# A two-block network on one core: convolutions, norms and the last residual put in other places

**Profiler page.** How to read it: one execution, slowest core, us unless ns; L and a number is a source line. 1 busy time by engine, 2 the same in 40 slices (tenths; PEclk the granted TensorE clock), 3 DMA queues, 4 the chain that set the end, 5 groups by cost and what they waited for, 6 DMA issues and landing times.

```text
span 1963.7 us, 26272 instructions
## 1 busy us (share of the span) xinstructions
PE 1898.9 (97%) x9362; PEld 1565.1 (80%) x9362; DVE 1013.5 (52%) x1639; ACT 1084.8 (55%) x1510; POOL 258.7 (13%) x302
## 2 busy tenths in 40 slices
PE   7999989999999999999989999999999989999996
PEld 6887778877888888878878888888788868888885
DVE  5466655445514132448888877688633263133134
ACT  7555565534433333454578997788564554344342
POOL 0100001100111111111111111111111101111110
PEclk9999989999999999989999999999999989999998
DMA  7854448852888898959777768867879859988884
GB/s 232 182 118 115 122 119 191 199 125 76 207 193 195 192 193 190 198 131 213 175 169 185 175 163 214 203 170 172 218 177 194 182 111 206 194 192 193 194 173 107
DMA packets 94345, 341.56 MB, mean 174 GB/s; under 512 B 10488, under 2 KB 10488, under 8 KB 93984
## 3 DMA queue, kind: packets, MB, share of 16 engines
q0 software_dynamic: 42912, 155.21, 43.8%
q1 hardware_dynamic: 46800, 169.14, 29.5%
q10 hardware_dynamic: 4528, 15.81, 2.2%
HBM read 335.85 MB, written 4.28 MB: 173 GB/s over the span
## 4 chain that ended last, share of the span: by engine, by line
PE 81%; DVE 11%; ACT 3%; DVEq 2%; DMA 2%; issue 2%; ACTq 0%; SPq 0%
PE bank L383 21%; PE bank L384 21%; PE bank L385 21%; DVE ssum L2014 5%; PE bank L492 2%; PE bank L494 2%; PE bank L493 2%; PE work L461 1%; PE work L509 1%; DVE xt L2048 1%; PE bank L398 1%; PE bank L400 1%; PE bank L399 1%; DMA wl<-in_weights 1%; PE work L759 1%
## 5 line engine op out<-in xcount | busy, mean ns | idle before, releaser
L933 ACT ACTIVATE wh<-raw 128x1024 fp32r<-128x1024 f32 x298 | 315.2, 1058 | 603.6 <-PE bank L385 543.8
L383 PE MATMUL bank<-XAh,wh 128*128 128x512 f32 x1408 | 556.2, 395 | 13.3 <-DVE XAl L1542 9.8
L385 PE MATMUL bank<-XAh,wl 128*128 128x512 f32 x1408 | 549.9, 391 | 0.0
L384 PE MATMUL bank<-XAl,wh 128*128 128x512 f32 x1408 | 549.6, 390 | 0.0
L913 POOL DMA_DIRECT2D wl<-in_weights x298 | 258.5, 867 | 1672.1 <-ACT wl L934 1635.6
L383 PEld LDWEIGHTS bank<-XAh,wh 128*128 128x128 f32 x1408 | 265.3, 188 | 72.0 <-issue 15.7
L934 ACT ACTIVATE wl<-raw 128x1024 fp32r<-128x1024 f32 x298 | 310.8, 1043 | 0.0
L385 PEld LDWEIGHTS bank<-XAh,wl 128*128 128x128 f32 x1408 | 265.3, 188 | 56.3
L384 PEld LDWEIGHTS bank<-XAl,wh 128*128 128x128 f32 x1408 | 265.5, 189 | 54.2 <-issue 0.7
L383 PE MATMUL bank<-XBh,wh 128*128 128x512 f32 x720 | 282.2, 392 | 0.4 <-DVE wl L1489 0.4
L385 PE MATMUL bank<-XBh,wl 128*128 128x512 f32 x720 | 280.6, 390 | 0.0
(11 more groups left out here) (343 smaller groups left out, 2093.5 us busy)
## 6 DMA issues: line engine op xcount, KB each, us to landing
raw<-in_weights SPq DMA_DIRECT2D x294, 512.0 KB, 6.7
wl<-in_weights POOLq DMA_DIRECT2D x290, 512.0 KB, 7.9
arena<-scratch ACTq DMA_DIRECT2D x20, 512.0 KB, 5.4
wraw<-in_weights SPq DMA_DIRECT2D x12, 512.0 KB, 7.5
raw<-in_weights SPq DMA_DIRECT2D x8, 384.0 KB, 4.1
wl<-in_weights POOLq DMA_DIRECT2D x8, 384.0 KB, 5.9
h<-in_xT SPq DMA_DIRECT2D x4, 512.0 KB, 8.0
spill<-cst ACTq DMA_DIRECT2D x8, 256.0 KB, 6.8
```

Of the source, the lines that this page charges most:

```text
L383: mm(bank[s][:, 0:w], hi, tile(X[0], k, w), start=(n == 0), stop=False)
L384: mm(bank[s][:, 0:w], hi, tile(X[1], k, w), start=False, stop=False)
L385: last = mm(bank[s][:, 0:w], lo, tile(X[0], k, w), start=False, stop=(n == len(kts) - 1))
L933: act_(wh[j % 4][:, :], raw[a % 2][:, :], ACT.Copy)
```

**Starting point.**

| | before |
|---|---|
| median of 3 runs | 1965.12 us |
| the profiled execution | 1965.54 us, span 1963.7 us |
| TensorE / VectorE / ScalarE busy | 97% / 52% / 55% |
| TensorE busy, 240 to 260 us (granted clock 0.83) | 16.01 of 20 us |
| TensorE busy, 260 to 282 us (0.99) | 15.86 of 22 us |
| TensorE / VectorE busy, 985 to 1015 us (1.00) | 24.88 / 26.62 of 30 us |
| TensorE / VectorE busy, 1200 to 1260 us (1.00) | 60.00 / 38.49 of 60 us |
| TensorE busy, 1575 to 1605 us (0.89, then 1.00) | 26.66 of 30 us |
| TensorE busy, 1940 to 1964 us (0.65) | 8.08 of 24 us |

**Task.**

```python
def causal_depthwise_conv(u, w, b): ...          # 31 taps in one branch, 4 taps ahead of the SSD
def second_block(x, ...):
    h = rms_norm(x, mix_pre_g)
    proj = h @ w_in
    ...
    conv_out = conformer_conv_branch(u_glu, ...)   # depthwise, 31 taps, layer norm, pointwise
    ssm_out = ssd_branch(z, xbc, dt_raw, ...)      # 4-tap convolution, 8 groups of 4 heads
    mixed = (g_conv * conv_out + g_ssm * ssm_out) @ w_out
    x = x + rms_norm(mixed, mix_post_g)
    h = rms_norm(x, ffn_pre_g)
    gt, up = jnp.split(h @ w_gate_up, 2, axis=-1)
    f = (jax.nn.silu(gt) * up) @ w_down
    return x + rms_norm(f, ffn_post_g)
```

**Modification.** Five things are done. (1) In the first block, the SiLU of the recurrence's gate goes ahead of the memory loop on ScalarE, and VectorE takes a softmax normalisation and the memory tiles in another order. (2) The last of the first SSD group's four convolutions is done in slot 3 instead of 4, and two of the 64 depthwise parts leave the slots ahead of it for group 5, which had 4 + 3 ahead of its own work and now has 4 + 5. (3) At the second FFN three strips run abreast on the arriving tiles instead of two, the norm's sums and its spread go into the fourth strip, and three of its strips get their low part from VectorE. (4) For 5 of 8 tiles the last residual is added by TensorE (two identity products into a PSUM bank), and ScalarE copies the sum out. (5) The stores are of one tile each, in another order.

```diff
-LOCAL = [AT["xo"] + n for n in range(4, 8)]
+LOCAL = [AT["xo"] + n for n in range(4, 8)] + [AT["gu0"] + n for n in range(4, 7)]
+BY_PE = 5
...
+                        if between:
+                            between()
                         pe.wait_ge(sq_done, done)
...
-                    strip_pair(AT["gu0"], XA, tiles_from("ffn"))
-                    for n in range(2, 2 * nt):
+                    strips_abreast(AT["gu0"], 3, XA, tiles_from("ffn"))
+                    strip_part(AT["gu0"] + 3, XA, range(2), first=True)
+                    norm_cols(NORM["ffn"])
+                    strip_part(AT["gu0"] + 3, XA, range(2, 5))
+                    norm_spread(NORM["ffn"], 4)
+                    strip_part(AT["gu0"] + 3, XA, range(5, KT), last=True)
+                    for n in range(4, 2 * nt):
                         strip(AT["gu0"] + n, XA)
-                        if n == 2:
-                            norm_cols(NORM["ffn"])
-                        elif n == 3:
-                            norm_spread(NORM["ffn"], 4)
...
-            norm_cols(NORM["ffpost"], SQN["ffpost"] + KT)
+            sums = [work[0], work[1], bank[0], bank[1], bank[2]]
+            def old_residual(n):
...
+                mm(sums[n][:, :], ident, tile(h, n), start=True, stop=False)
+            norm_cols(NORM["ffpost"], SQN["ffpost"] + KT, between=lambda: old_residual(0))
+            old_residual(1)
             norm_spread(NORM["ffpost"], 5)
+            for n in range(BY_PE):
+                if n > 1:
+                    old_residual(n)
+                pe.wait_ge(sem("out_x"), n + 1)
+                mm(sums[n][:, :], ident, tile(acc, n), start=False, stop=True).then_inc(sem("out_sum"), 1)
...
-            parts = [(0, 2), (2, 2), (4, 2), (6, 1), (7, 1)]
...
+            for n in (0, 1, 2, 5, 3, 6, 4, 7):
...
+            act.wait_ge(sem("gg_raw"), HG)
+            for t in range(HG):
+                act_(tile(hgg, t), tile(hgg, t), ACT.Silu).then_inc(sem("gg_s"), 1)
+            out_sums(HG - 1)
...
-                if s == 1:
-                    act.wait_ge(sem("gg_raw"), HG)
-                    for t in range(HG):
-                        act_(tile(hgg, t), tile(hgg, t), ACT.Silu).then_inc(sem("gg_s"), 1)
...
+            for n in range(BY_PE):
+                act.wait_ge(sem("out_sum"), n + 1)
+                act_(tile(h, n), sums[n][:, :], ACT.Copy)
+                act.drain().then_inc(sem("result_pe"), 1)
...
-                    if t == HG - 1 and l > 5:
-                        for n in range(3 * l - 18, 3 * l - 15):
+                    if t == HG - 1 and l == 6:
+                        for n in range(4):
                             mem_sum(n)
...
+                if t == HG - 1:
+                    fox_normalise(t - 1, 2)
                 gather(t, LEVELS - 1)
-                if t == HG - 1:
-                    sub_direct(AT["mem"])
...
-                if t:
+                if 0 < t < HG - 1:
                     fox_normalise(t - 1, 2)
                 fox_strips(t, 8)
                 fox_strips(t, 9)
                 if t == HG - 1:
+                    sub_direct(AT["mem"])
                     for n in range(2):
                         mem_low(n)
...
-                    for n in range(2, 6):
+                    for n in range(2, KT):
                         mem_low(n)
...
-            for n in range(6, KT):
-                mem_low(n)
             sub_direct(AT["mem"] + 2)
-            for n in range(6, KT):
+            for n in range(4, KT):
                 mem_sum(n)
...
-            dw_slots = {(-1, k): 1 for k in range(6)}
+            dw_slots = {(-1, k): 1 for k in range(4)}
...
-            dw_ahead = {(5, 0): 4, (5, 2): 3}
+            dw_ahead = {(5, 0): 4, (5, 2): 5}
...
-                    if g + 1 < GROUPS and (k < 3 or k == 4):
+                    if g + 1 < GROUPS and (k < 3 or k == (3 if g < 0 else 4)):
                         convolve(g + 1, min(k, 3))
...
+            sub_local(AT["gu0"] + 4)
             cols_recip(NORM["ffn"])
+            sub_local(AT["gu0"] + 5)
...
-            for n in range(KT + 1):
+            for n in range(BY_PE):
+                STT(tile(acc, n), tile(acc, n), V("ffpost_g", n), r[:, :], ALU.mult, ALU.mult)
+                dve.drain().then_inc(sem("out_x"), 1)
+            for n in range(BY_PE, KT + 1):
                 if n < KT:
                     STT(xt[:, n % 2, :], tile(acc, n), V("ffpost_g", n), r[:, :], ALU.mult, ALU.mult)
```

More of the change, by code:

```diff
@@ L402, in strip_part, with strips_abreast @@
                     ins.then_inc(strip_done, 1)
-            def strip_pair(j, X, xn):
-                for n in (j, j + 1):
+            def strips_abreast(j, count, X, xn):
+                for n in range(j, j + count):
                     low_ready(n)
@@ L410, in strip_pair @@
                     pe.wait_ge(x_ready, xn[k] + 1)
-                    for s in (j % 4, (j + 1) % 4):
+                    for s in [n % 4 for n in range(j, j + count)]:
                         hi, lo = wh[s][:, k * P:(k + 1) * P], wl[s][:, k * P:(k + 1) * P]
@@ L434, in norm, with norm_cols @@
                 mm(w[:, :], ones, ssum[:, :], start=True, stop=True).then_inc(wk_done[b], 1)
-            def norm_cols(k, done=None, total=None):
+            def norm_cols(k, done=None, total=None, between=None):
                 w = work_bank(("norm", k), 3)
@@ L708, in _ @@
             norm_cols(NORM["pre"], total=fsum)
-            strip_pair(AT["dt"], XA, tiles_from("pre"))
+            strips_abreast(AT["dt"], 2, XA, tiles_from("pre"))
             for n in range(1, 2 * KT):
@@ L843, in _ @@
                     strip(AT[f"down{c}"] + n, XB, kts=range(nt), xn=tiles_from(f"g{c}", nt) if n == 0 else None)
-            norm_cols(NORM["ffpost"], SQN["ffpost"] + KT)
-            norm_spread(NORM["ffpost"], 5)
+            sums = [work[0], work[1], bank[0], bank[1], bank[2]]
+            def old_residual(n):
+                if n > 1:
+                    pe.wait_ge(bank_free[n - 2], sum(j % 4 == n - 2 for j in range(NS)))
+                elif used[n]:
+                    pe.wait_ge(wk_free[n], used[n])
+                mm(sums[n][:, :], ident, tile(h, n), start=True, stop=False)
+            norm_cols(NORM["ffpost"], SQN["ffpost"] + KT, between=lambda: old_residual(0))
+            old_residual(1)
+            norm_spread(NORM["ffpost"], 5)
+            for n in range(BY_PE):
+                if n > 1:
+                    old_residual(n)
+                pe.wait_ge(sem("out_x"), n + 1)
+                mm(sums[n][:, :], ident, tile(acc, n), start=False, stop=True).then_inc(sem("out_sum"), 1)
         @block.sync
@@ L898, in _, with store @@
                 load(j)
-            parts = [(0, 2), (2, 2), (4, 2), (6, 1), (7, 1)]
[L900 to L903, removed]
+            def store(n):
+                sp.dma_start(outT[:, n * S:(n + 1) * S], tile(h, n)).then_inc(sem("stored"), 16)
+            for n in (0, 1, 2, 5, 3, 6, 4, 7):
+                if n < BY_PE:
+                    sp.wait_ge(sem("result_pe"), n + 1)
+                else:
+                    sp.wait_ge(sem("result"), n - BY_PE + 1)
+                store(n)
+            sp.wait_ge(sem("stored"), 16 * KT)
         @block.gpsimd
@@ L1156, in _ @@
                 if s == 0:
-                    out_sums(HG - 1)
                     root(NORM["mem"], dst=memrstd, w=NMEM)
@@ L2285, in _, with gated @@
             for c, nt in enumerate(CHUNK2):
[L2286 to L2301, removed]
+                def gated(u, i):
+                    j, x = AT[f"gu{c}"] + u, xt[:, u // 2, :]
+                    ps = taken(j, i)
+                    leave(TTop(x, ps[:, :], rstd[:, :], ALU.mult), j)
+                    dve.drain().then_inc(sem("ff_g"), 1)
+                    dve.wait_ge(sem("ff_s"), i * 2 + (k + u // 2 + 1))
+                    TTop(x, x, sq[:, u // 2, :], ALU.mult)
+                    dve.drain()
+                    TTop(x, x, rstd[:, :], ALU.mult)
+                    dve.drain()
+                    ps = taken(j + 1, i)
+                    leave(TTop(x, x, ps[:, :], ALU.mult), j + 1)
+                    dve.drain()
+                    split(x, XB, i * 2 + u // 2)
+                    dve.drain()
+                if c == 0:
+                    for i in range(nt // 2):
+                        for u in (0, 2):
+                            gated(u, i)
+                            if (i, u) == (0, 0):
+                                sub_local(AT["gu0"] + 6)
+                else:
+                    with dve.Fori(0, nt // 2) as i:
+                        for u in (0, 2):
+                            gated(u, i)
                 k += nt
@@ L2318, in _ @@
             r = wait_full(dve, ("spread", NORM["ffpost"]))
-            for n in range(KT + 1):
+            for n in range(BY_PE):
+                STT(tile(acc, n), tile(acc, n), V("ffpost_g", n), r[:, :], ALU.mult, ALU.mult)
```

(4 more changed lines are left out.)

**Outcome.** Faster: a run takes 0.89% less time than it did.

The changed kernel took 1947.69 us in the median of 4 runs (1944.54 to 1950.16), the kernel before 1965.01 us, now with a fourth run (1963.64 to 1966.58). The ratio is 0.9911, with a 95% interval of 0.989 to 0.9931: 17.3 us less. The profiled execution, 1945.30 us with a span of 1943.5 us, is one of the two shorter ones of the four (1944.54 and 1945.30 us; the other two took 1950.09 and 1950.16 us); it is 20.2 us shorter than the profiled execution of before.

A forecast was written before the change was run, and what follows sets the result against it. TensorE, busy 97% of the span, was taken to bound the kernel, so gains lie only where it stands. The terms 3 + 4.5 - 1 + 4.3 + 2 gave 12.8 us, so 1952.5 us, range 1947 to 1958.

The forecast's parts named there:

- five terms: Across the kernel: first block 3 us, first SSD group 4.5, group 5 minus 1, FFN start 4.3, tail 2 us gained.
- the first block's: End of recurrence and start of memory strips: 3 us gained of 7.7 us of waits for the normalisation and a weight.
- the cost in the sixth SSD group: Group 5, where the 6.3 us of moved depthwise parts go: 1 us subtracted from the gain.
- The other three: First SSD group 4.5 us, start of the second FFN 4.3 us and tail 2 us, all gained.
- A discount without a row behind it: First block: only 3 of 7.7 us counted, as the SiLUs now stand in front of other ScalarE work.
- the gain: First SSD group: waits of 2.8 and 2.3 us; two parts of 3 us each leave VectorE, 4.5 us gained.
- the one that said that VectorE idles in the sixth group: Group 5: the 6.3 us go where TensorE has out-projection strips and VectorE idles, so only 1 us is subtracted.
- FFN start: Second FFN: third strip fills gaps between tiles, fifth strip starts near 1600.5 instead of 1605 us, 4.3 us gained.
- Tail: End of kernel: VectorE takes about 8.8 us, TensorE's fp32 sums reach about 1959, copy and stores follow: 2 us gained.

**Why the prediction held in its time and missed in its terms.**

The time foreseen was 1952.5 us with a range from 1947 to 1958 us, a gain of 12.8 us; 1947.69 us was measured, faster as forecast and at the lower edge of the range. Of the five terms, two were wrong by a factor of about three: the first block's (3 us foreseen, 9.0 measured) and the cost in the sixth SSD group (1 us foreseen, 3.6 measured). The other three were nearer. That the time lies in the range is in part luck: the two misses work against each other, and two of the four runs, 1944.5 and 1945.3 us, lie below the range.

**The main cause of the gain is the first block's passage from the recurrence to the memory strips, and it was put at a third.** The prediction counted 3 us there: it saw waits of 3.9 us for a softmax normalisation and 3.8 us for a memory weight, and took more than half off, because the SiLUs would stand in front of other ScalarE work. (Of the 3.9 us only the stop of 3.4 us stands in this place; the other 0.5 us are still there after the change.) The trace shows 9.0 us between the first norm and the first spread of the memory loop. With that part of the change alone put into the kernel before, the time fell from 1963.5 to 1952.3 us, and that stretch of its trace by 9.3 us. Three things were missed.

- The clock behind the stops. VectorE did the softmax normalisation after three sums, a gather and a weight subtraction; TensorE stood 3.36 us for it, and the granted clock was 0.66 over 246 to 256 us, where the stop ends and the work goes on. Six turns took 1.54 us and now take 0.82; over the passage the clock cost 2.35 us. Behind the weight's stop of 3.84 us it cost another 1.2 us. The table of the time before showed the clock of the first stretch, 0.83 over 20 us, and the sum did not use it.
- A memory tile's wait of 1.5 us that went with VectorE's new order. With that order alone the kernel took 1957.2 us against 1963.5, 6.3 us less, though the stop had cost 3.4 us and one of 1.4 us took its place: the stops give 2.0 us, the clock 2.35 and the tile 1.5, together 5.9 of the 6.4 us by which the stretch is shorter in its trace.
- ScalarE's idle time. ScalarE had 5.5 us idle ahead of the memory loop's turned tiles, and the SiLUs with their table load fill 3.5 us of that. With the SiLUs alone moved, the weight's wait fell from 3.8 to 0.7 us, and the kernel took 1960.6 us against 1963.5; a DMA wait of 1.8 us, and lower clocks behind that one and behind a tile's wait of 2.1 us, took back part of it. A discount without a row behind it was the failing step. "ScalarE: Activation LUTs" of the Trainium skill, in its section on what a table load costs, measures about 1283 ns for the load; the trace agrees, 1.28 us each.

**SSD: the gain was right, the cost was too small.** Two of the 64 parts of the depthwise convolution went from ahead of the first SSD group to the sixth. The prediction had 4.5 us gained in the first group and 1 us lost in the sixth. The profile of the changed kernel shows 4.2 us gained from the end of the first block's work to the second group, and 3.6 us lost by the seventh. The failing step is the one that said that VectorE idles in the sixth group. It had 38.5 us of work in 60 us on average, but behind the place of the parts it idled only 2.40 and 0.98 us, waiting for TensorE. The two parts are 6.3 us of work; they used that up, and the chain behind them ends in the products that TensorE waits for. Its stop there went from 1.45 us to 3.68 us in the changed kernel's trace, and it was 4.93 and 7.75 us in the traces of two kernels with the same SSD. The differences are those of a ScalarE wait for a DMA early in the group, 0, 1.16 and 3.96 us. With three parts in the group, a wait of 3.6 us there left TensorE's stop at 1.4 to 1.5 us. From the second group's turns to the seventh's, the kernels with three parts there need 257.2 to 257.5 us in five traces and those with five parts 260.9, 263.4 and 265.0 us. With the two parts put back, the first group stood 5.7 us again, and the kernel took 0.9921 of the time before, which the intervals do not tell from the 0.9911 of the changed one. So the earlier slot of the convolution frees nothing by itself in that trace, and moving the parts gains about what it loses, or less.

**FFN start: the schedule was right, the clock was left out.** 4.3 us were foreseen, by running three strips on the arriving tiles and starting the fifth strip sooner (the times given for that, 1605 and 1600.5 us, differ by 4.5 us). From the first tile to the fifth strip it is 25.2 us instead of 30.0, 4.8 us; in the changed kernel with the old start put back it was 29.8 us. Another 1.3 us came after the fifth strip, as the kernel before ran at 0.66 of the clock over 1605 to 1610 us behind its stop of 1.8 us and the changed one has no stop there. With the old start in the changed kernel the stop came back and the low clock did not, so the 1.3 us are not a sure part of the gain.

**Tail: 2 us foreseen, 2.9 us measured.** At the end TensorE adds the last residual for five of eight tiles, by ten fp32 products. They were reckoned between the two clocks; they ran at the higher one, 0.86 us each. Two of them fill the two 0.7 us gaps of the last norm. With those two put after the spread, the granted clock fell to 0.81, the spread took 2.05 instead of 1.05 us, the first product 0.5 us longer, and the tail was 18.2 instead of 16.7 us. So 1.5 us of the 2.9 come from the clock. The other 1.4 us go with VectorE's shorter row of scalings and additions, 9.2 instead of 11.8 us up to the last addition; the stores, now of one tile each, were not tried alone.

The five terms as measured sum to 18.6 us of the 20.2 us of the profiled pair; the rest is 0.9 us of input loads and 0.7 us ahead of the SSD. The medians show 17.3 us. The changed kernel's runs lie at 1944.5 to 1945.3 and 1950.1 to 1950.2 us. The sixth group's stop differs by 4 us between traces and could account for that, but the two longer runs have no trace, and it stays open.

**What to carry to other kernels.**

A stop of TensorE costs its length and what the granted clock may lose behind it, here 2.35 us behind one of 3.4 us and nothing behind one of 1.7 us: read the clock of the next 10 us before pricing the stop, and read the durations of the same matmuls at either clock. A busy share averaged over a long stretch doesn't tell whether work fits there; ask which wait ends behind the place where the work is put, and what else that idle time was taking up: the sixth group's slack had absorbed a DMA wait of 3.6 us until two more parts used it. Small useful products in the gaps of a norm can pay by keeping the clock up (1.5 us here), besides being done.

**What the runs showed of the hardware that was not expected.**

- A stop of 1.8 us at the start of the second FFN was followed by a granted clock of 0.66 over 5 us in four traces (the kernel before, and the kernel before with VectorE's order alone, with the SiLUs alone and with both). A stop of 1.7 us at the same place was followed by 1.00 in one (the changed kernel with the old FFN start). What made the difference is open; it is worth 1.3 us.
- With two gaps of 0.70 and 0.69 us among the short products of the last norm the clock was 0.81 over 5 us; with an fp32 product of two records in each gap it stayed at 1.00.
